# Three of four gate quarters of an adaLN layer as row products on VectorE

## The chip, the cores and the metric

The kernel runs on all 8 cores of one Trainium2 chip, one program per core. Each core keeps 128 of the 1024 tokens as its own: it computes the keys, values and latents of all tokens and the output rows of its own. The metric is the device time in microseconds of the slowest core.

## The reference

One decoder layer in float32: a combined input projection feeds eight stick-breaking heads and four latent-attention heads; their normed outputs go through one output projection; a SwiGLU feed-forward follows. Both halves are modulated by vectors made from a conditioning vector `c`:

```
mod = silu(c) @ w_ada + b_ada
shift1, scale1, gate1, shift2, scale2, gate2 = split(mod, 6)
x = x + gate1 * (mixed @ w_out)
x = x + gate2 * ffn
```

Only the two gates matter here. Each is a row of 1024 numbers, the sum over 1024 elements of silu(c) times a row of weights, needed by every token. The kernel makes them in four quarters of 512 columns: quarters 0 and 1 are gate1, 2 and 3 are gate2.

## The kernel before

Five engine queues are written out by hand as one block each (sync, gpsimd, scalar, vector, tensor), every engine runs its queue in order, and counted semaphores join them. Matrix products keep float32 accuracy by splitting each operand into a high and a low part: ScalarE (ACT) makes the high part of a weight chunk, VectorE (DVE) the low part (`split(i)`, L583 and L948), and TensorE (PE) does three products per tile (`three`, L1460 to L1462).

In order of time on PE: keys (to 87 us), values (`v_mm`, to 131), queries and the query latents cq (`q_mm`), with `modulation_columns` (L1578) inside, the latents of the own four token blocks (a loop over eight k steps, with a turn of `q_sb` at step 3 and of `cqn` at step 7), then `latents(4)` to `latents(7)` between stick-breaking scores and the steps called `side`. A side step is a piece of work on PE (`side`, L1672 on) whose result ACT or DVE takes out of a PSUM bank (`side` on either engine); the lists `PE_SIDES`, `ACT_SIDES` and `DVE_SIDES` hold their order, which the semaphore counts are read from, and `evacuated` makes PE wait until a bank is empty.

The four gate quarters are side steps. For quarter n, SP loads four pieces of 512 KB (two rows of 128 x 512 each, `load_gate`, L411). PE multiplies the eight weight tiles by silu(c) in four column groups, two tiles each (`"g"`, L1683); ACT copies the result to `g_row` (L733); PE adds up the groups and spreads the sum to all partitions (`"gs"`, L1686); DVE adds it to the bias in `gates` (L1217). Quarters 0, 1 and 2 stand among the stick-breaking heads; quarter 3 is made after the output projection.

The bias goes from `gate_bias` to `gates` in one load of 1 MB behind the first quarter's pieces (L419). The modulation of the second norm uses the other way of making such a sum: `ada2_step` (L1056 on) adds weight rows times silu(c) on DVE into `acc2`, from a ring of four buffers, and `modulation_columns` adds up the partitions on PE.

On DVE the stretch between values and latents holds the odd work: value copies (L1131), split(7) and split(8), the second modulation (L1136, L1138), the copy of `cq` (L1140), split(9), the mean square of cq, the low query part `QPL` (L1146), `cqn` (L1148), split(10), the low part `cqTL` (L1152), then `low_out` (L1157), the copies of the latents that free PE's banks.

Of the kernel before, what the change touches and what calls it, by code (L numbers as in the profile page):

```python
# [17 lines left out]
P = 128  # L18
# [50 lines left out]
GATE_PIECES = [(172, 176, 180, 184), (124, 140, 128, 144), (132, 148, 112, 184), (120, 100, 104, 92)]  # L69
# [14 lines left out]
PE_SIDES = [("qup", 0), ("ckT", 0), ("ckT", 1), ("g", 0), ("kv", 0), ("gs", 0), ("kv", 1), ("kv", 2), ("g", 1), ("qup", 1), ("ckT", 2), ("gs", 1), ("kv", 3), ("ckT", 3), ("g", 2), ("kv", 4), ("kv", 5), ("kv", 6), ("kv", 7), ("qTn", 0), ("gs", 2), ("krT", 0), ("krT", 1), ("qTr", 0), ("g", 3), ("gs", 3)]  # L84
ACT_SIDES = [("qup", 0), ("ckT", 0), ("ckT", 1), ("g", 0), ("kv", 0), ("kv", 1), ("kv", 2), ("g", 1), ("qup", 1), ("ckT", 2), ("kv", 3), ("ckT", 3), ("g", 2), ("kv", 4), ("kv", 5), ("kv", 6), ("kv", 7), ("qTn", 0), ("krT", 0), ("krT", 1), ("qTr", 0), ("g", 3)]
DVE_SIDES = [("ckT", 0), ("ckT", 1), ("gs", 0), ("gs", 1), ("ckT", 2), ("ckT", 3), ("gs", 2), ("qTn", 0), ("krT", 0), ("krT", 1), ("qTr", 0), ("gs", 3)]
SQUARE_ORDER = [("kv", 0), ("kv", 1), ("kv", 2), ("qup", 0), ("qup", 1), ("kv", 3), ("kv", 4), ("kv", 5), ("kv", 6), ("kv", 7)]
SIDE_BANK = {("ckT", 0): 4, ("ckT", 1): 0, ("kv", 0): 0, ("kv", 2): 0, ("qup", 1): 2, ("ckT", 2): 0, ("kv", 3): 2, ("kv", 4): 0, ("kv", 6): 0, ("qTn", 0): 2, ("gs", 2): 4, ("krT", 0): 0, ("krT", 1): 0, ("qTr", 0): 4, ("g", 3): 0, ("gs", 3): 1}
# [52 lines left out]
def build(nc, io):  # L141
# [60 lines left out]
    gate_w = [[at(f"gate_w{n}{g}", [P, 2, BANK], F32, GATE_PIECES[n][g]) for g in range(4)] for n in range(4)]  # L202
    g_row = [at("g_row0", [P, BANK], F32, 170), at("g_row1", [P, BANK], F32, 118)]
# [78 lines left out]
    def pair(b):  # L282
# [6 lines left out]
        cq_copied q_copied v_mm v_even v_odd e_mm low_sq low_copied a2_done turn_mm qp_h qp_l cqn_done cqT_h cqT_l low_done kr_done gate_mm gate_v side_mm  # L289
# [6 lines left out]
    ada2_in = [ctx.enter_context(nc.semaphore(f"ada2_in{k}")) for k in range(4)]  # L296
    gate_w_in = [ctx.enter_context(nc.semaphore(f"gate_w_in{n}")) for n in range(2)]
# [53 lines left out]
    def _(sp):  # L351
# [13 lines left out]
        def load_ada2(s):  # L365
            if s >= 4:
                sp.wait_ge(sem["ada2_acc"], s - 3)
            else:

                sp.wait_ge(sem["ada_mm"], 5 + s // 2)  # L370
            sp.dma_start(ada2[s % 4][:], io["ada2"][s]).then_inc(ada2_in[s % 4], 16)
# [37 lines left out]
        for i in range(I_Q + 1, I_QUP + 1):  # L409
            load_early(i)  # L410

        def load_gate(n, pieces):
            for g in pieces:
                sp.dma_start(gate_w[n][g][:].rearrange("p r n -> p (r n)"), io["ada_g"][4 * n + g]).then_inc(gate_w_in[n % 2], 16)

        sp.wait_ge(sem["gate_mm"], 1)
# [4 lines left out]
        sp.wait_ge(sem["s_qk"], 2)  # L421
        load_gate(1, range(4))
        load_early(I_UK + 1)
        sp.wait_ge(sem["s_qk"], 3)
        sp.wait_ge(sem["side_mm"], side_mm_count(("g", 0)))
        load_gate(2, range(4))
        load_early(I_UV)

        def load_late(j):
            s = j % NR  # L430
            if j >= NR:
                sp.wait_ge(sem["pe_late"], j - NR + 1)
# [17 lines left out]
            sp.dma_start(draw[s][:], io[name][n]).then_inc(d_in[s], 16)  # L450

        for j in range(N_LATE):
            load_late(j)
            if j == 3:
                sp.wait_ge(sem["m_tr"], MH)
                load_gate(3, range(4))
                sp.wait_ge(sem["ck_l"], 1)
                sp.dma_start(xq[:], io["xq"]).then_inc(sem["xq_in"], 16)
# [111 lines left out]
    def _(act):  # L570
# [100 lines left out]
        A(junk[0][:, 0:QR], cq[:], ACT.Square, accum_out=ssx[:, SS_CQ:SS_CQ + 1]).then_inc(sem["cq_sq"], 1)  # L671
# [25 lines left out]
        def low_squares(m):  # L697

            act.wait_ge(sem["low_copied"], m + 1)
            for n, c in ((0, slice(0, KVR)), (1, slice(KVR, LOW))):  # L700
                act.wait_ge(sem["cq_sq"], 1)
# [12 lines left out]
        def side(what, g):  # L714
# [9 lines left out]
            elif what == "qTn":  # L724
                A(QNH[:], four(b), ACT.Copy).then_inc(sem["side_a"], 1)
            elif what == "qTr":
                A(QR1[:], four(b), ACT.Copy).then_inc(sem["side_a"], 1)
            elif what == "krT":
                A(KRH[:, BANK * g:BANK * (g + 1)], b, ACT.Copy).then_inc(sem["side_a"], 1)
            elif what == "g":  # L730
                if g:
                    act.wait_ge(sem["side_mm"], side_mm_count(("gs", g - 1)))
                A(g_row[g // 3][:], b, ACT.Copy).then_inc(sem["side_a"], 1)  # L733
            else:
                A(kn[:, g, :], b, ACT.Copy).then_inc(sem["side_a"], 1)
# [81 lines left out]
        side("g", 0)  # L817
# [15 lines left out]
        side("g", 1)  # L833
# [11 lines left out]
        side("g", 2)  # L845
# [88 lines left out]
    def _(dve):  # L934
# [119 lines left out]
        def ada2_step(s):  # L1054

            k, c = divmod(s, 2)  # L1056
            dve.wait_ge(ada2_in[s % 4], 16 * (s // 4 + 1))
# [69 lines left out]
        split(6)  # L1127
        for m in range(0, NT, 2):
# [20 lines left out]
        split(10)  # L1149
        dve.wait_ge(sem["cqT_h"], 3)  # L1150
# [52 lines left out]
        def side(what, g):  # L1203
            item = what, g
            if what == "gs":
                dve.wait_ge(sem["side_mm"], side_mm_count(item))
                dve.wait_ge(sem["gates_in"], 16)
            else:
                dve.wait_ge(sem["side_a"], side_a_count(item))
# [5 lines left out]
            elif what == "gs":  # L1215
                c = slice(BANK * (g % 2), BANK * (g % 2 + 1))
                V.tensor_tensor(gates[:, g // 2, c], b, gates[:, g // 2, c], ALU.add).then_inc(sem["side_v"], 1)  # L1217
# [104 lines left out]
        side("gs", 0)  # L1322
# [8 lines left out]
        side("gs", 1)  # L1331
# [15 lines left out]
        side("gs", 2)  # L1347
# [79 lines left out]
        for u in range(N_UNIT):  # L1427
# [8 lines left out]
            if u == 1:  # L1436
                side("gs", 3)
# [14 lines left out]
    def _(pe):  # L1452
# [143 lines left out]

        def mask_own_block(bank, kind):
# [30 lines left out]
        for kt in range(KD):  # L1628
            if kt == 3:
# [40 lines left out]
        def side(what, g):  # L1670
# [6 lines left out]
            elif what == "g":  # L1677

                pe.wait_ge(gate_w_in[g % 2], 64 * (g // 2 + 1))
                for r in range(2):  # L1680
                    for q in range(4):
                        k = 2 * q + r
                        last = mm(ps[32 * q:32 * q + 32, b, :], silu_c[:, k:k + 1].broadcast_to([P, 32]), gate_w[g][q][:, r, :], start=(r == 0), stop=(r == 1))  # L1683
            elif what == "gs":
                pe.wait_ge(sem["side_a"], side_a_count(("g", g)))
                last = mm(ps[:, b, :], per_group[:, 0:1].broadcast_to([P, P]), g_row[g // 3][:], start=True, stop=True)  # L1686
# [151 lines left out]
        side("g", 0)  # L1838
# [4 lines left out]
        evacuated("g", 0)  # L1843
        side("gs", 0)
# [5 lines left out]
        evacuated("gs", 0)  # L1850
# [7 lines left out]
        side("g", 1)  # L1858
# [4 lines left out]
        evacuated("g", 1)  # L1863
        side("gs", 1)
        evacuated("qup", 1)
        side("kv", 3)
        evacuated("gs", 1)
# [7 lines left out]
        side("g", 2)  # L1875
# [3 lines left out]
        evacuated("g", 2)  # L1879
# [10 lines left out]
        side("gs", 2)  # L1890
# [3 lines left out]
        evacuated("gs", 2)  # L1894
# [168 lines left out]
```

## Time and profile before

| | us |
|---|---|
| median of 3 runs | 388.21 (388.12 to 388.93) |
| profiled execution, whole | 388.79 |
| its span, slowest core (core 2) | 387.0 |
| spans of the 8 cores | 383.7 to 387.0 |
| PE busy | 352.0 (91%) |
| DVE busy | 277.2 (72%) |
| ACT busy | 203.3 (53%) |
| POOL busy | 43.6 (11%) |

The profile is of one execution on its slowest core; times are microseconds from the first instruction. The 1.8 us between the span and the whole time lie outside the core's first and last instruction. Shares of the whole span hide the stages: in the stage table of the profile an engine can be full in one stretch and half idle in the next. A row of a timeline gives the start, the length, the engine, the line, what is written and read, how many, and in brackets the idle time of the engine before it and who ended it.

### The profile page before, as it was taken

The numbers are of one execution on the slowest core, as the hardware profiler recorded it, in microseconds if no ns is written. First come the engines' busy times: TensorE is split into PE (matmuls) and PEld (weight loads), VectorE is DVE, ScalarE is ACT, GpSimd is POOL, SyncE is SP. The second block draws the span as 40 slices with busy tenths as digits, with TensorE's granted clock in tenths as the row PEclk, the third lists the DMA queues.
The fourth block names the chain that finished last, engine by engine and source line by source line (L and its number), as shares of the span: only waits on it lengthen the run. The fifth ranks groups of instructions, "written<-read, shape, count | busy, mean of one in ns | idle before, by whom it ended". The sixth has DMA issues, their size and how long they took to land.

```text
span 387.0 us, 5118 instructions; the slowest of 8 cores (383.7 to 387.0 us)
## 1 busy us (share of the span) xinstructions
PE 352.0 (91%) x2021; PEld 287.1 (74%) x2021; DVE 277.2 (72%) x310; ACT 203.3 (53%) x252; POOL 43.6 (11%) x41
## 2 busy tenths in 40 slices
PE   0689988999999999999996979989969999999995
PEld 0456666888888899999674858889837888888884
DVE  0474766959884422469999974786868898898982
ACT  3231614434023413138885766777677678777850
POOL 2000001000000000010499250130000000000000
PEclk9999989999999988999999989999999999999999
DMA  6999932965944060821551052066999999999931
GB/s 165 341 340 340 335 129 85 292 234 160 286 134 167 4 196 2 278 103 61 219 217 56 0 218 109 8 216 236 307 323 339 351 333 347 350 345 344 339 133 54
DMA packets 16455, 82.18 MB, mean 212 GB/s; under 512 B 2096, under 2 KB 2224, under 8 KB 10032
## 3 DMA queue, kind: packets, MB, share of 16 engines
q1 hardware_dynamic: 16432, 81.86, 62.9%
q8 instruction: 16, 0.26, 0.3%
q14 instruction: 7, 0.06, 0.0%
HBM read 81.33 MB, written 0.52 MB: 211 GB/s over the span
## 4 chain that ended last, share of the span: by engine, by line
PE 70%; DVE 12%; DMA 6%; issue 5%; ACT 3%; SPq 2%; POOLq 0%; POOL 0%; DVEq 0%; ACTq 0%
PE ps L1460 19%; PE ps L1462 18%; PE ps L1461 18%; DMA ada<-ada 4%; PE ps L1456 4%; DVE left L1195 3%; PE ps L1592 3%; DMA x_in<-xT 2%; PE ps L1468 1%; SPq L357 1%; PE ps L1578 1%; PE ps L1497 1%; DVE beta L1201 1%; PE ps L1615 1%; PE ps L1474 1%
## 5 line engine op out<-in xcount | busy, mean ns | idle before, releaser
L952 DVE TENSOR_TENSOR dL<-draw,dH 128x2048 fp32r<-128x2048 f32 x36 | 81.0, 2288 | 9.7 <-ACT dH L593 9.5
L593 ACT ACTIVATE dH<-draw 128x2048 fp32r<-128x2048 f32 x36 | 67.3, 1916 | 3.0 <-DMA draw<-down 1.6
L1460 PE MATMUL ps<-WH,hH 128*128 128x512 f32 (+1 forms) x128 | 45.2, 353 | 0.5 <-DVE low L1157 0.5
L1461 PE MATMUL ps<-WL,hH 128*128 128x512 f32 (+1 forms) x128 | 44.8, 350 | 0.0
L1462 PE MATMUL ps<-WH,hL 128*128 128x512 f32 (+1 forms) x128 | 44.7, 349 | 0.0
L490 POOL TENSOR_TENSOR rms<-ms,nhalf 128x1 f32<-128x1 f32 (+3 forms) x12 | 16.6, 1390 | 209.8 <-DVE ms L960 201.9
L1460 PE MATMUL ps<-dH,h2H 128*128 128x512 f32 x88 | 35.6, 405 | 1.6 <-DVE h2L L1419 1.6
L1462 PE MATMUL ps<-dH,h2L 128*128 128x512 f32 x88 | 34.4, 391 | 0.0
L1461 PE MATMUL ps<-dL,h2H 128*128 128x512 f32 x88 | 34.3, 390 | 0.0
L948 DVE TENSOR_TENSOR WL<-raw,WH 128x1792 fp32r<-128x1792 f32 (+4 forms) x13 | 23.5, 1808 | 12.2 <-ACT WH L583 12.1
L1460 PE MATMUL ps<-hH,WH 128*128 128x512 f32 x64 | 26.7, 418 | 1.1 <-DVE hL L1011 1.0
L1460 PEld LDWEIGHTS ps<-WH,hH 128*128 128x128 f32 x128 | 24.2, 189 | 3.3 <-DVE low L1157 0.8
L1461 PEld LDWEIGHTS ps<-WL,hH 128*128 128x128 f32 x128 | 24.2, 189 | 2.5
L1462 PEld LDWEIGHTS ps<-WH,hL 128*128 128x128 f32 x128 | 24.2, 189 | 2.5
L1462 PE MATMUL ps<-hH,WL 128*128 128x512 f32 x64 | 25.7, 402 | 0.0
L1461 PE MATMUL ps<-hL,WH 128*128 128x512 f32 x64 | 25.6, 401 | 0.0
L583 ACT ACTIVATE WH<-raw 128x1792 fp32r<-128x1792 f32 (+4 forms) x13 | 19.4, 1498 | 11.4 <-DMA raw<-w_e 4.5
L619 ACT ACTIVATE hH<-x_in,mod 128x512 fp32r<-128x512 f32 x16 | 11.4, 721 | 26.3 <-DVE x_in L1005 26.3
L1195 DVE TENSOR_TENSOR_SCAN left<-omb 128x1023 f32<-128x1023 f32 x8 | 19.9, 2481 | 3.6 <-ACT omb L685 3.6
L1460 PEld LDWEIGHTS ps<-dH,h2H 128*128 128x128 f32 x88 | 16.5, 188 | 5.4 <-DVE dL L952 1.3
L1462 PEld LDWEIGHTS ps<-dH,h2L 128*128 128x128 f32 x88 | 16.5, 188 | 3.5
L1461 PEld LDWEIGHTS ps<-dL,h2H 128*128 128x128 f32 x88 | 16.6, 188 | 3.4 <-issue 0.2
(269 smaller groups left out, 753.4 us busy)
## 6 DMA issues: line engine op xcount, KB each, us to landing
draw<-gu SPq DMA_DIRECT2D x22, 1024.0 KB, 11.1
draw<-down SPq DMA_DIRECT2D x11, 1024.0 KB, 12.9
ada<-ada SPq DMA_DIRECT2D x8, 1024.0 KB, 12.5
ada<-ada SPq DMA_DIRECT2D x16, 512.0 KB, 6.3
gate_w<-ada_g SPq DMA_DIRECT2D x16, 512.0 KB, 6.9
x_in<-xT SPq DMA_DIRECT2D x8, 512.0 KB, 9.9
draw<-wout SPq DMA_DIRECT2D x4, 1024.0 KB, 5.9
raw<-w_q SPq DMA_DIRECT2D x4, 896.0 KB, 8.1
```

Of the source, the lines that this page charges most:

```text
L490: G.tensor_tensor(rms[:, row, at0:at0 + n], ms[:, row, at0:at0 + n], nhalf[:, 0:n], ALU.pow).then_inc(sem["pow_done"], 1)
L583: A(WH[s][:, 0:width(i)], raw[s][:, 0:width(i)], ACT.Copy).then_inc(sem["w_h"], 1)
L593: A(late_high(j)[:], draw[j % NR][:], ACT.Copy).then_inc(sem["d_h"], 1)
L619: A(hH[:, hf, j, :], x_in[:, j, c], ACT.Identity, bias=mod1[:, j:j + 1]).then_inc(sem["hH_done"], 1)
L948: V.tensor_tensor(WL[s][:, 0:width(i)], raw[s][:, 0:width(i)], WH[s][:, 0:width(i)], ALU.subtract).then_inc(sem["w_l"], 1)
L952: V.tensor_tensor(dL[j % NR][:], draw[j % NR][:], late_high(j)[:], ALU.subtract).then_inc(sem["d_l"], 1)
L1195: V.tensor_tensor_scan(l[:, 1:S], x[:, 0:S - 1], x[:, 0:S - 1], 1.0, ALU.mult, ALU.bypass).then_inc(sem["s_scan"], 1)
L1456: return nc.tensor.transpose(out, src, ident[:])
L1460: mm(out, lhs[0], rhs[0], start=first, stop=False, skip_group_check=shared)
L1461: mm(out, lhs[0], rhs[1], start=False, stop=False, skip_group_check=shared)
L1462: return mm(out, lhs[1], rhs[0], start=False, stop=last, skip_group_check=shared)
L1592: last = mm(ps[:, b, 0:c.stop - c.start], l, w[:, kt % 2, c], start=(kt == 0 and k == 0), stop=(kt == KD - 1 and k == 2))
```

## The change

Quarters 0 to 2 leave the side steps. Their 12 pieces of 512 KB go through a ring of four buffers (`gate_ring`, in the order `GATE_RING`); homes 0 and 1 lie in the raw slot of the second value chunk, home 2 in `acc2`, home 3 in the raw slot of a query chunk. DVE multiplies each piece's two rows by silu(c) and adds them up in `gate_sum` (`gate_rows`), 24 operations among the work between values and latents. PE adds up the partitions and spreads the sum with one product by a matrix of ones per quarter (`gate_spread`): at k step 3 and k step 7 of the latents' loop and before `latents(4)`. DVE adds it to the bias (`gate_add`) before the latents are copied, after `low_out(3)` and after the first latent means. The products `"g"` and `"gs"` of these quarters, their ACT copies and PE's waits for them fall away. SP issues the ring's loads between the chunks w_e and w_qup and before the gate bias. Quarter 3 stays as it is. ACT's square of cq gets a buffer of its own, `low_squares` waits for gate_spread(0), and the second output chunk's load no longer waits for a gate step.

The diff, cut to its core:

```diff
-GATE_PIECES = [(172, 176, 180, 184), (124, 140, 128, 144), (132, 148, 112, 184), (120, 100, 104, 92)]
+GATE_PIECES = (120, 100, 104, 92)
+GATE_SUM_KB = (9.9375, 25, 172)
+GATE_RING_KB = (188, 192, 176, 180)
+GATE_RING = [0, 1, 0, 1, 0, 1, 2, 0, 1, 3, 0, 2]
...
-        for i in range(I_Q + 1, I_QUP + 1):
+        for i in range(I_Q + 1, I_E):
             load_early(i)
...
+        def load_gate_rows(n):
+
+            s = GATE_RING[n]
+            if s in GATE_RING[:n]:
+                last = max(k for k in range(n) if GATE_RING[k] == s)
+                sp.wait_ge(sem["gate_acc"], 2 * (last + 1))
+            elif s < 2:
+                sp.wait_ge(sem["v_mm"], NT)
+            elif s == 2:
+                sp.wait_ge(sem["gate_mm"], 1)
+            else:
+                sp.wait_ge(sem["q_mm"], 1)
+            sp.dma_start(gate_ring[s][:].rearrange("p r n -> p (r n)"), io["ada_g"][n]).then_inc(rows_in[s], 16)
+
+        load_gate_rows(0)
+        load_gate_rows(1)
+        load_early(I_E)
+        load_gate_rows(2)
+        load_early(I_E + 1)
+        load_gate_rows(3)
+        load_early(I_QUP)
+        for n in range(4, len(GATE_RING)):
+            load_gate_rows(n)
+
         sp.wait_ge(sem["turn_mm"], 1)
-        load_gate(0, range(4))
         sp.dma_start(gates[:], io["gate_bias"]).then_inc(sem["gates_in"], 16)
...
+        def gate_rows(n):
+
+            g = n // 4
+            dve.wait_ge(rows_in[GATE_RING[n]], 16 * (N_ADA2 // 4 + GATE_RING[:n + 1].count(GATE_RING[n])))
+            for r in range(2):
+                k = 2 * (n % 4) + r
+                w, a = gate_ring[GATE_RING[n]][:, r, :], gate_sum[g]
+                if k == 0:
+                    V.tensor_scalar(a[:], w, silu_c[:, 0:1], None, ALU.mult).then_inc(sem["gate_acc"], 1)
+                else:
+                    dve.wait_ge(sem["gate_acc"], 8 * g + k)
+                    V.scalar_tensor_tensor(a[:], w, silu_c[:, k:k + 1], a[:], ALU.mult, ALU.add).then_inc(sem["gate_acc"], 1)
...
+        gate_rows(0)
         split(7)
+        gate_rows(1)
         split(8)
+        gate_rows(2)
+        gate_rows(3)
...
+        gate_rows(4)
+        gate_rows(5)
+        gate_rows(6)
         dve.wait_ge(sem["q_mm"], 1)
         V.tensor_copy(cq[:], ps[:, 1, 0:QR]).then_inc(sem["cq_copied"], 1)
+        gate_rows(7)
         split(9)
...
+        gate_rows(8)
+        gate_rows(9)
         dve.wait_ge(sem["qp_h"], 1)
...
         split(10)
+        gate_rows(10)
+        gate_add(0)
+        gate_rows(11)
         dve.wait_ge(sem["cqT_h"], 3)
...
         for m in range(4):
             low_out(m)
+        gate_add(1)
         low_squares()
         low_sums()
         low_means(0)
+        gate_add(2)
...
+        def gate_spread(g):
+
+            pe.wait_ge(sem["gate_acc"], 8 * (g + 1))
+            pe.wait_ge(*((sem["cq_copied"], 1), (sem["gate_v"], 1), (sem["qp_l"], 1))[g])
+            mm(ps[:, side_bank(("gs", g)), :], ones[:], gate_sum[g][:], start=True, stop=True).then_inc(sem["side_mm"], 1)
...
                 last.then_inc(sem["turn_mm"], 1)
+                gate_spread(0)
             elif kt == KD - 1:
+                gate_spread(1)
                 pe.wait_ge(sem["cqn_done"], 1)
...
+        gate_spread(2)
         latents(4)
+        evacuated("gs", 0)
         stick_scores(0)
-        pe.wait_ge(sem["gate_v"], 1)
+        evacuated("gs", 1)
         side("qup", 0)
         latents(5)
+        evacuated("gs", 2)
         latents(6)
```

## Rows read from the trace of the kernel before

**Rows 1.** Stage table: stretch; length, busy us (count) by engine; clock, DMA share, GB/s.

```profile
131.40:162.80 31.40, 31.40 (x184) 29.78 (x182) 9.35 (x14) 8.46 (x12) 0.55 (x1) 0.89 0.41 123
172.10:224.90 52.80, 49.22 (x377) 37.26 (x378) 50.82 (x51) 39.59 (x65) 25.87 (x15) 1.00 0.29 109
```

**Rows 2.** Timeline of PE from the queries to latents(4).

```profile
131.36 0.56 PE L1592 MATMUL ps<-WH,hH 128*128 128x512 f32 x2
...
138.67 4.41 PE L1578 MATMUL ps<-ones,acc 128*128 128x1 f32 x32
...
153.47 0.39 PE L1460 MATMUL ps<-WH,hH 128*128 128x320 f32 x1
...
155.31 0.31 PE L1460 MATMUL ps<-WH,hH 128*128 128x320 f32 x1
...
163.35 0.42 PE L1460 MATMUL ps<-WH,hH 128*128 128x320 f32 x1 [0.52 <-DVE low L1157]
```

**Rows 3.** Stage table of DVE alone (length, busy), then its timeline.

```profile
131.60:162.00 30.40, 8.38 (x11) 0.89 0.40 119
...
147.80 0.56 DVE L1140 COPY cq<-ps 128x384 f32<-128x384 f32 x1 [4.32 <-PE ps L1592]
150.21 1.49 DVE L948 TENSOR_TENSOR WL<-raw,WH 128x1280 fp32r<-128x1280 f32 x1 [1.85 <-ACT WH L583]
...
154.38 0.69 DVE L1146 TENSOR_TENSOR QPL<-ps,QPH 128x512 fp32r<-128x512 f32 x1 [2.61 <-ACT QPH L675]
...
155.43 1.36 DVE L948 TENSOR_TENSOR WL<-raw,WH 128x1152 fp32r<-128x1152 f32 x1
162.03 0.87 DVE L1152 SCALAR_TENSOR_TENSOR cqTL<-ps,cols,cqTH 128x128 fp32r<-128x128 f32 x3 [5.24 <-ACT cqTH L679]
```

**Rows 4.** Chain that ended last: start, length, what (a "g", a "gs").

```profile
184.81 1.90 PE ps L1683 x16
...
295.10 0.86 PE ps L1686 x2
```

**Rows 5.** Timeline of DVE, two operations of 512 columns from SBUF.

```profile
104.58 0.43 DVE L1104 TENSOR_SCALAR turns<-turns 128x512 f32<-128x512 f32 x1
...
107.77 1.42 DVE L1110 SCALAR_TENSOR_TENSOR ang<-turns,ang 128x512 f32<-128x512 f32 x2
```

**Rows 6.** DMA issues: count, KB each, us to landing; third, the second gate group.

```profile
raw<-w_uv SPq DMA_DIRECT2D x1, 512.0 KB, 3.2
...
raw<-w_e SPq DMA_DIRECT2D x1, 640.0 KB, 4.3
...
DMA to landing us min/median/max: 5.3/7.0/8.8
...
gates<-gate_bias SPq DMA_DIRECT2D x1, 1024.0 KB, 10.6
```

**Rows 7.** Timeline of DVE from the first scan to the keys.

```profile
172.12 2.29 DVE L1195 TENSOR_TENSOR_SCAN left<-omb 128x1023 f32<-128x1023 f32 x1 [3.63 <-ACT omb L685]
...
188.19 0.17 DVE L1178 TENSOR_SCALAR ms<-ssx 128x4 f32<-128x4 f32 x1 [0.48 <-ACT junk L705]
...
192.04 0.68 DVE L1217 TENSOR_TENSOR gates<-ps,gates 128x512 f32<-128x512 f32 x1
...
206.64 0.67 DVE L1217 TENSOR_TENSOR gates<-ps,gates 128x512 f32<-128x512 f32 x1
...
227.62 0.69 DVE L1219 TENSOR_TENSOR QNL<-ps,QNH 128x512 fp32r<-128x512 f32 x1 [0.51 <-ACT QNH L725]
```

**Rows 8.** Timeline of POOL, two of its roots.

```profile
188.65 3.58 POOL L490 TENSOR_TENSOR rms<-ms,nhalf 128x8 f32<-128x8 f32 x1 [18.82 <-DVE ms L960]
...
210.27 3.89 POOL L490 TENSOR_TENSOR rms<-ms,nhalf 128x4 f32<-128x4 f32 x2 [0.17 <-DVE ms L960]
```

**Rows 9.** Timeline of PE at ckT(3); stage table, columns as in rows 1.

```profile
207.37 0.66 PE L1456 MATMUL ps<-ident,low 128*128 128x128 f32 x4 [2.11 <-DVE gates L1217]
...
230.00:232.00 2.00, 2.00 (x12) 2.00 (x11) 1.37 (x2) 0.60 (x1) 0.42 (x1) 0.51 0.29 123
```

More of the change, by code:

```diff
@@ L201, in build @@
     acc2 = at("acc2", [P, 2 * D], F32, 172)
-    gate_w = [[at(f"gate_w{n}{g}", [P, 2, BANK], F32, GATE_PIECES[n][g]) for g in range(4)] for n in range(4)]
-    g_row = [at("g_row0", [P, BANK], F32, 170), at("g_row1", [P, BANK], F32, 118)]
+    gate_w = [at(f"gate_w{g}", [P, 2, BANK], F32, GATE_PIECES[g]) for g in range(4)]
+    gate_ring = [at(f"gate_ring{s}", [P, 2, BANK], F32, kb) for s, kb in enumerate(GATE_RING_KB)]
+    gate_sum = [at(f"gate_sum{g}", [P, BANK], F32, kb) for g, kb in enumerate(GATE_SUM_KB)]
+    g_row = at("g_row", [P, BANK], F32, 118)
+    cq_junk = at("cq_junk", [P, QR], F32, 168.5)
     KH = at("KH", [P, 4, S], F32R, 124)
@@ L295, in build @@
     ada1_in = [ctx.enter_context(nc.semaphore(f"ada1_in{k}")) for k in range(KD)]
-    ada2_in = [ctx.enter_context(nc.semaphore(f"ada2_in{k}")) for k in range(4)]
-    gate_w_in = [ctx.enter_context(nc.semaphore(f"gate_w_in{n}")) for n in range(2)]
+    rows_in = [ctx.enter_context(nc.semaphore(f"rows_in{k}")) for k in range(4)]
     w_in = [ctx.enter_context(nc.semaphore(f"w_in{k}")) for k in range(6)]
@@ L370, in load_ada2 @@
                 sp.wait_ge(sem["ada_mm"], 5 + s // 2)
-            sp.dma_start(ada2[s % 4][:], io["ada2"][s]).then_inc(ada2_in[s % 4], 16)
+            sp.dma_start(ada2[s % 4][:], io["ada2"][s]).then_inc(rows_in[s % 4], 16)
         def load_early(i):
@@ L455, in _ @@
                 sp.wait_ge(sem["m_tr"], MH)
-                load_gate(3, range(4))
+                for g in range(4):
+                    sp.dma_start(gate_w[g][:].rearrange("p r n -> p (r n)"), io["ada_g"][12 + g]).then_inc(sem["gate_w_in"], 16)
                 sp.wait_ge(sem["ck_l"], 1)
@@ L670, in _ @@
         act.wait_ge(sem["cq_copied"], 1)
-        A(junk[0][:, 0:QR], cq[:], ACT.Square, accum_out=ssx[:, SS_CQ:SS_CQ + 1]).then_inc(sem["cq_sq"], 1)
+        A(cq_junk[:], cq[:], ACT.Square, accum_out=ssx[:, SS_CQ:SS_CQ + 1]).then_inc(sem["cq_sq"], 1)
         split(9)
@@ L700, in low_squares @@
             for n, c in ((0, slice(0, KVR)), (1, slice(KVR, LOW))):
-                act.wait_ge(sem["cq_sq"], 1)
+                act.wait_ge(sem["side_mm"], side_mm_count(("gs", 0)))
                 if m > 4 or n:
@@ L730, in side @@
             elif what == "g":
-                if g:
-                    act.wait_ge(sem["side_mm"], side_mm_count(("gs", g - 1)))
-                A(g_row[g // 3][:], b, ACT.Copy).then_inc(sem["side_a"], 1)
+                A(g_row[:], b, ACT.Copy).then_inc(sem["side_a"], 1)
             else:
@@ L844, in _ @@
         stick_beta(6)
-        side("g", 2)
         stick_copy(4)
@@ L1056, in ada2_step @@
             k, c = divmod(s, 2)
-            dve.wait_ge(ada2_in[s % 4], 16 * (s // 4 + 1))
+            dve.wait_ge(rows_in[s % 4], 16 * (s // 4 + 1))
             a = acc2[:, D * c:D * (c + 1)]
@@ L1127, in _, with gate_add @@
         split(6)
+        def gate_rows(n):
[9 more added lines that the diff above has]
+                    V.scalar_tensor_tensor(a[:], w, silu_c[:, k:k + 1], a[:], ALU.mult, ALU.add).then_inc(sem["gate_acc"], 1)
+        def gate_add(g):
+            c = slice(BANK * (g % 2), BANK * (g % 2 + 1))
+            dve.wait_ge(sem["side_mm"], side_mm_count(("gs", g)))
+            dve.wait_ge(sem["gates_in"], 16)
+            V.tensor_tensor(gates[:, g // 2, c], ps[:, side_bank(("gs", g)), :], gates[:, g // 2, c], ALU.add).then_inc(sem["side_v"], 1)
         for m in range(0, NT, 2):
@@ L1204, in side @@
             item = what, g
[L1205 to L1209, printed above, removed]
+            dve.wait_ge(sem["side_a"], side_a_count(item))
             b = ps[:, side_bank(item), :]
@@ L1436, in _ @@
             if u == 1:
-                side("gs", 3)
+                gate_add(3)
         for j in range(J_DOWN + 2, N_LATE):
@@ L1677, in side @@
             elif what == "g":
-                pe.wait_ge(gate_w_in[g % 2], 64 * (g // 2 + 1))
+                pe.wait_ge(sem["gate_w_in"], 64)
                 for r in range(2):
@@ L1682, in side @@
                         k = 2 * q + r
-                        last = mm(ps[32 * q:32 * q + 32, b, :], silu_c[:, k:k + 1].broadcast_to([P, 32]), gate_w[g][q][:, r, :], start=(r == 0), stop=(r == 1))
+                        last = mm(ps[32 * q:32 * q + 32, b, :], silu_c[:, k:k + 1].broadcast_to([P, 32]), gate_w[q][:, r, :], start=(r == 0), stop=(r == 1))
             elif what == "gs":
                 pe.wait_ge(sem["side_a"], side_a_count(("g", g)))
-                last = mm(ps[:, b, :], per_group[:, 0:1].broadcast_to([P, P]), g_row[g // 3][:], start=True, stop=True)
+                last = mm(ps[:, b, :], per_group[:, 0:1].broadcast_to([P, P]), g_row[:], start=True, stop=True)
             elif what == "ckT":
```

43 lines of the change are left out of this document (6 added, 37 removed).

## The prediction, made before the changed kernel was run

> **What bounds the kernel now.** I read the stage table first, at two stretches. In 131.4 to 162.8 us (the end of the values, then the queries and the first latents) PE has no idle time at all and DVE works 9.35 of 31.4 us; in 172.1 to 224.9 (stick-breaking heads beside the gate rows and the keys) it is the other way round: DVE works 50.82 of 52.8 us, PE has gaps [rows 1]. The timeline of PE then gives the fixed points of the first stretch: values end and queries begin at 131.4, the modulation columns end at 143.1, the latents' fourth k step runs from 153.5 to 155.3, and latents(4) starts at 163.35 after a gap of 0.52 us for DVE's low_out(0) [rows 2]. The timeline of DVE shows the room: beside its 8.38 us of work 22.0 us of idle time lie between 131.6 and 162.0, cut into pieces, the largest of them before cq and cqTL [rows 3]. So the change takes work from PE and DVE where DVE decides, and puts work on PE where PE decides and on DVE where DVE has room.
>
> **PE, taken away and added.** A quarter's "g" holds PE 1.9 us and its "gs" 0.86 us, so three quarters free 3 x 2.76 = 8.3 us of PE between 184 and 223; three gate_spreads, each one f32 128x512 product of the same kind as "gs", cost 3 x 0.86 = 2.6 us [rows 4]. Two of them stand inside the latents' k loop, where PE has no gap to put them in, the third right behind it, where 0.52 us of gap exists [rows 2]. With everything else on time, latents(4) starts 2.6 - 0.5 = 2.1 us later. That is the floor of the cost.
>
> **DVE, added.** 12 pieces of two row products of 128x512 each. A scalar_tensor_tensor of that size from SBUF, each waiting for the one before, takes 0.71 us (two in 1.42), a tensor_scalar 0.43 us [rows 5]. A piece is 1.42 us, the first of a quarter 1.14, together 9 x 1.42 + 3 x 1.14 = 16.2 us, against 22.0 us of idle time. It fits in sum; the question is whether the pieces arrive in time, since DVE runs its queue in order and split(7), split(8), cq, split(9), QPL, cqn and split(10) now stand behind pieces.
>
> **The ring.** Homes 0 and 1 are the values' raw slot, so no piece is asked for before 131.5, and the first seven pieces but one use only these two homes. Each trip is: products done, SP issues, landing, products. The trace has a landing of 512 KB alone in 3.2 us (w_uv), the quickest of the second group of four gate pieces in 5.3, and 640 KB in 4.3 us in the very stretch in question (w_e) [rows 6]. Bounds: 3.2 and 5.3 us; I take 4.3, because one or two transfers will be in flight here, as when w_e was loaded, and the other SP loads (w_e, w_qup) go between. With 0.1 us from event to issue:
> - pieces 0 and 1 issued at 131.6 and 132.0, landed 135.9 and 136.3. Piece 0 done 137.05, split(7) 139.05 (PE wants it at 143.1: hidden), piece 1 done 140.45, split(8) 141.95 (wanted when the queries end, 147.8: hidden).
> - piece 2 issued 137.15, landed 141.45, done 143.35; piece 3 issued 140.55, landed 144.85, done 146.25; piece 4 issued 143.45, landed 147.75, done 148.9; piece 5 issued 146.35, landed 150.65, done 152.05; piece 6 (third home) done 153.45.
> - Only now the cq copy, at 153.5 instead of 147.8 [rows 3]. gate_spread(0) waits for it (bank 1): PE is there at 153.5, so 0.6 us are lost. Behind cq_sq ACT splits chunk 9; in the trace split(9) starts on DVE 2.4 us after the cq copy does and takes 1.5 [rows 3]: 156.1, done 157.55. PE wants it after gate_spread(0) and the fourth k step, at 153.5 + 0.6 + 0.86 + 1.8 = 156.7: another 0.9 us lost.
> - pieces 7, 8, 9, with QPL, cqn and split(10) at the 2.4 us that they take from 154.38 on [rows 3], bring DVE to 162.65, piece 10 to 164.05. cqn is done at 161.3; its turn, just before the loop's last k step, comes later.
> - the gate bias is now issued behind pieces 10 and 11, at 156.2. It took 10.6 us behind 2 MB [rows 6]; behind 1 MB I estimate 8, so it lands at 164.2, gate_add(0) ends at 164.85, piece 11 at 166.25, cqTL at 167.05, low_out(0) at 167.5.
> - PE ends the latents' loop at 157.6 + 7.5 + 0.86 = 166.0, does gate_spread(2) until 167.2 and then waits for low_out(0): latents(4) at 167.55 instead of 163.35. **Cost: 4.2 us.**
>
> The same walk with 3.2 us gives only the floor, 2.1 us (split(9) is ready, the bias lands before it is wanted); with 5.3 us the cq copy slips to 156.5, the bias lands at 168, and latents(4) starts 8.2 us late. The Trainium skill, page "SBUF — State Buffer", section "The DMA setup-cost knee", puts a transfer at a fixed 2 us plus its bytes at 436 GB/s and asks for large ones; for 512 KB that makes an estimate of 3.2 us, so by that rule the sum would be the floor. The trace agrees for one transfer alone (w_uv, 3.2 us) and has 4.3 to 5.3 us with others in flight [rows 6], so the walk goes by those.
>
> **The other added waits.** PE waits for gate_add(0), (1), (2) ahead of scores(0), qup(0) and latents(6); DVE has done them before low_out(0), after low_out(3) and after low_means(0). gate_add(1) and (2), 0.6 us each, lie in the 3.6 us in which DVE waits for the first omb [rows 7]. Both at nothing; if that cover went, 1.2 us. SP's later orders (w_uk and on) wait for PE, not for the queue. The late stage keeps its order.
>
> **What comes back after 172.** DVE decides there, so only its own queue counts. low_means(1) waits 0.48 us for ACT's squares, which stand behind the copy of the first gate row: that goes. The gate adds at 192.04 and 206.64 took 0.68 and 0.67 us, some 0.6 of queue each, since neighbours overlap: they go too. The third gives nothing, because DVE then waits 0.51 us for ACT's QNH anyway [rows 7]. Against the full 1.7 us stands POOL: its root for latents_normed(1) ends at 192.23, just when the first add started, and its chain up to the queries' root at 210.27 has 0.17 us of idle time left [rows 8], so it follows low_means(1) only by 0.48 + 0.17 = 0.65 us, and latent_queries waits for that root. Bounds 0.5 and 1.7, I take 1.0, the middle. PE's own gaps, such as the 2.11 us at 207.37 for the second gate add, open elsewhere, since scores(3) and its omb come before DVE asks for them [rows 9].
>
> From 230 on the chain of waits is mostly PE's own queue, and every later load hangs on it, so the shift is carried to the end. Forecast: 388.2 + 4.2 - 1.0 = **391.4 us**; the profiled execution (span 387.0, whole 388.8) would become 390.2 and 392.0. Its whole time lies 0.6 above the median of 388.2.
>
> **Rivals.**
> 1. *The homes turn faster.* Landing as w_uv, 3.2 us: +2.1 - 1.0 to 1.7, that is 388.6 to 389.3. For it: DMA engines are 0.41 busy in this stretch [rows 1]. Against: the eight cores ask for the same pieces at the same moment, and w_e took 4.3 there.
> 2. *They turn more slowly.* 5.3 us as for a group: +8.2 - 0.5, 395.9. PE would then stand still for over 3 us waiting for cq. A half clock may follow: in 230 to 232, after PE's last waits for DVE, the granted clock was 0.51, the lower of its two levels [rows 9]. The Trainium skill, "TensorE: Matmul & The Clock Gate", section "HAM oscillation — how this bites in real kernels", says that PE left waiting starts again throttled; no term of mine includes that.
> 3. *Faster: PE's relief decides after 172.* If DVE is full there only because PE and ACT feed it late, the 8.3 us let the stage close up: the 0.48, three adds at 0.6 and the PE gap of 2.11 before ckT(3), 4.4 us in all. With the floor of 2.1 that gives 385.9. It decides from the point where the stage gives back more than the first stretch loses. Against: DVE's 96% [rows 1].
>
> **Chances.** Forecast 0.56, rival 1 0.15, rival 2 0.19, rival 3 0.10. The forecast's own range, landings of 4.0 to 4.7 us, is 389.5 to 393.5. For 8 in 10 I leave out rival 3 and the far end of rival 2: 388.8 to 395.5. A difference under 0.2% (0.8 us) can hardly be told from none here: slower 0.81 (forecast, rival 2, part of 1), same 0.08, faster 0.11.
>
> **What would show it.** After: PE's first gate_spread starts behind a gap of about half a microsecond, the fifth k step behind another; the cq copy stands after 152; gate pieces land in 4 to 4.6 us; latents(4) starts 3 to 5 us late against the end of the values; from there to the last key sums DVE takes about 1 us less. The prediction is wrong if pieces land in about 3 us, if the cq copy is on time, or if the stage after 172 shrinks by more than 2 us.

## The result, and the profile after

The changed kernel took 404.62 us in the median of four runs (400.05 to 410.19), the kernel before 388.57 beside it. Two of the four were disturbed on one die and are left out, as are all such executions below (where too few remain, no interval or no ratio is given), so the **ratio is 1.0301, 95% interval 1.0271 to 1.0331**: some 399.9 us against 388.2, where 391.4 was forecast. The profiled execution took 400.2 us, its span 398.1 on core 1, the slowest.

From the page of after: first busy time and share of the span, then the chain's shares by engine and by line, then the costliest group of the new products (count, busy us and mean ns, idle time before it and what ended that), and last the ring's issues (KB each, median us from issue to landing).

```profile
PE 346.1 (87%) x1973; PEld 285.7 (72%) x1973; DVE 293.8 (74%) x334; ACT 201.1 (51%) x249; POOL 43.7 (11%) x41
...
PE 61%; DVE 15%; DMA 12%; issue 5%; ACT 3%; SPq 2%; POOL 1%; POOLq 0%; DVEq 0%; ACTq 0%
...
L1153 DVE SCALAR_TENSOR_TENSOR gate_sum<-gate_ring,silu_c,gate_sum 128x512 f32<-128x512 f32 x21 | 15.8, 750 | 6.7 <-DMA gate_ring<-ada_g 6.1
...
gate_ring<-ada_g SPq DMA_DIRECT2D x12, 512.0 KB, 5.8
```

The ring's loads now stand in the chain, and a piece takes 5.8 us to land on this core (5.4 in the median of the eight cores' medians; a trip, below, is the time from issue to landing). Where that falls, the timeline of PE on core 1 shows, from the end of the q turns to latents(4) (start, us, what; idle time before it and what ended that):

```profile
151.84 0.60 PE L1494 MATMUL ps<-ident,q_sb 128*128 128x128 f32 x4
...
160.47 2.04 PE L1639 MATMUL ps<-gate_sum,ones 128*128 128x512 f32 x2 [8.02 <-DVE cq L1180]
161.52 1.25 PE L1498 MATMUL ps<-WH,hH 128*128 128x320 f32 x1
162.58 0.47 PE L1499 MATMUL ps<-WL,hH 128*128 128x320 f32 x1
...
174.06 1.02 PE L1639 MATMUL ps<-gate_sum,ones 128*128 128x512 f32 x2
174.74 0.49 PE L1498 MATMUL ps<-WH,hH 128*128 128x320 f32 x1
```

PE stands still for 8.02 us before the first spread, where 0.6 was forecast and where the kernel before had no gap at all [rows 2]. Core 1 is the extreme: on the other seven cores this stop is 2.42 to 5.34 us, and the median of the eight is 4.38, that of core 7:

```profile
158.52 2.05 PE L1639 MATMUL ps<-gate_sum,ones 128*128 128x512 f32 x2 [4.38 <-DVE cq L1180]
```

What PE waited for on core 1 is in the chain of waits of the same stretch (start, us, what):

```profile
133.41 4.61 DMA gate_ring<-ada_g
138.05 0.50 DVE gate_sum L1150
138.57 0.75 DVE gate_sum L1153
139.38 1.79 issue
141.18 0.76 DVE gate_sum L1153
141.96 0.76 DVE gate_sum L1153
142.74 5.86 DMA gate_ring<-ada_g
148.62 0.76 DVE gate_sum L1153
149.41 0.76 DVE gate_sum L1153
150.19 6.46 DMA gate_ring<-ada_g
156.67 0.76 DVE gate_sum L1153
157.45 0.76 DVE gate_sum L1153
158.32 0.76 DVE gate_sum L1153
159.10 0.75 DVE gate_sum L1153
159.85 0.48 DVE cq L1180
160.47 2.04 PE ps L1639 x2
```

Three trips of the ring, 4.61, 5.86 and 6.46 us, stand one behind the other: that of piece 0, then those of pieces 3 and 5, which are issued when the products of the piece before them in their home are done. Behind them comes the cq copy. The stage table of after (columns as in [rows 1]) shows what the stop does to the clock:

```profile
133.00:146.00 13.00, 13.00 (x80) 11.95 (x79) 6.76 (x8) 3.55 (x3) 0.00 (x0) 1.00 0.76 230
...
152.40:160.40 8.00, 0.04 (x1) 0.00 (x0) 4.47 (x8) 0.04 (x1) 0.00 (x0) 0.72 0.61 167
160.40:164.00 3.60, 3.53 (x9) 2.53 (x10) 3.17 (x5) 3.27 (x5) 0.20 (x1) 0.50 0.99 320
164.00:168.00 4.00, 4.00 (x22) 4.00 (x21) 3.83 (x7) 0.00 (x0) 0.52 (x1) 0.72 1.00 327
```

After it PE runs 3.6 us at a granted clock of 0.50, the lower of its two levels (1.2 GHz), and the next 4.0 at 0.72 in the mean: 3.6 x 0.50 + 4.0 x 0.28 = 2.9 us of work lost on this core. On core 0, where the stop is 2.42 us, the granted clock from 152.4 to 168 is 1.00.

To compare runs whose chips grant different clocks I take four marks from DVE's timeline on every core: the end of the values' last copy, the first scan, the last key sums and KNL, the first low part of the keys. Medians of the eight cores:

| | values to first scan | scan to key sums | key sums to KNL | KNL to the first output |
|---|---|---|---|---|
| before | 38.9 | 54.2 | 8.5 | 146.9 |
| after | 48.4 | 53.3 | 9.2 | 146.9 |

So 9.5 us are lost between the values and the first scan, 0.9 comes back where DVE decides, 0.7 goes again behind the keys, and from there nothing changes.

### The profile page after: what moved, and what is told of

Read it like the earlier page. It is cut to its first block, busy times and chain, and to the rows that moved or that the text cites. A ratio compares the mean times of both kernels' runs of the same rounds, so it can differ in the third digit from the quotient of the medians.

```text
span 398.1 us, 5047 instructions; the slowest of 8 cores (392.3 to 398.1 us)
## 1 busy us (share of the span) xinstructions
PE 346.1 (87%) x1973; PEld 285.7 (72%) x1973; DVE 293.8 (74%) x334; ACT 201.1 (51%) x249; POOL 43.7 (11%) x41
## 4 chain that ended last, share of the span: by engine, by line
PE 61%; DVE 15%; DMA 12%; issue 5%; ACT 3%; SPq 2%; POOL 1%; POOLq 0%; DVEq 0%; ACTq 0%
PE ps L1498 18%; PE ps L1500 17%; PE ps L1499 17%; DMA gate_ring<-ada_g 4%; DMA ada<-ada 4%; DMA x_in<-xT 4%; DVE left L1241 4%; PE ps L1494 3%; DVE beta L1247 2%; DVE gate_sum L1153 2%; POOL rms L509 1%; SPq L364 1%; PE ps L1639 1%; DVE sq_sum L1032 1%; DVE ssx L1268 1%
## 5 line engine op out<-in xcount | busy, mean ns | idle before, releaser
L1498 PE MATMUL ps<-WH,hH 128*128 128x512 f32 (+1 forms) x128 | 46.6, 364 | 0.0
L1498 PEld LDWEIGHTS ps<-WH,hH 128*128 128x128 f32 x128 | 24.8, 194 | 3.5 <-issue 0.5
L1499 PEld LDWEIGHTS ps<-WL,hH 128*128 128x128 f32 x128 | 24.8, 193 | 3.0 <-issue 0.5
L1241 DVE TENSOR_TENSOR_SCAN left<-omb 128x1023 f32<-128x1023 f32 x8 | 19.2, 2395 | 2.7 <-ACT omb L704 2.7
L1153 DVE SCALAR_TENSOR_TENSOR gate_sum<-gate_ring,silu_c,gate_sum 128x512 f32<-128x512 f32 x21 | 15.8, 750 | 6.7 <-DMA gate_ring<-ada_g 6.1
```

What stands on the lines that cost most here:

```text
L1153: V.scalar_tensor_tensor(a[:], w, silu_c[:, k:k + 1], a[:], ALU.mult, ALU.add).then_inc(sem["gate_acc"], 1)
L1241: V.tensor_tensor_scan(l[:, 1:S], x[:, 0:S - 1], x[:, 0:S - 1], 1.0, ALU.mult, ALU.bypass).then_inc(sem["s_scan"], 1)
L1498: mm(out, lhs[0], rhs[0], start=first, stop=False, skip_group_check=shared)
L1499: mm(out, lhs[0], rhs[1], start=False, stop=False, skip_group_check=shared)
```

## The experiments

**First group.** The theories were: A, the trips of the ring set when DVE reaches the cq copy; B, the place of the copy in DVE's queue, with the half clock that follows; C, the products are too much work for DVE. And the prediction's rival 3, PE's relief. These runs, and those of the second group, fell on chips that grant about 0.90 of the clock, where the kernel before takes 407.5 and 409.4 us, so whole times are compared as ratios to it.

*The copy of cq, split(9) and the mean square ahead of pieces 4 to 9:*

```diff
-        gate_rows(4)
-        gate_rows(5)
-        gate_rows(6)
         dve.wait_ge(sem["q_mm"], 1)
         V.tensor_copy(cq[:], ps[:, 1, 0:QR]).then_inc(sem["cq_copied"], 1)
-        gate_rows(7)
         split(9)
         ...
+        gate_rows(4)
+        gate_rows(5)
+        gate_rows(6)
+        gate_rows(7)
         gate_rows(8)
```

> The copy of cq, split(9) and the mean square of cq stand ahead of pieces 4 to 9 in VectorE's queue; all else as in the changed kernel. Theory A (the ring's trips, 5 to 7 us each where I took 4.3, set when VectorE reaches the latents): PE's wait of 8 us before gate_spread(0) shrinks to under 2 us, but low_out(0) comes at the same time within 1.5 us, so the wait moves to gate_spread(2) or low_out, and the time stays at 398 to 401 us. Theory B (the cost is the place of the cq copy in the queue and the half clock that follows PE's wait): 391 to 394 us.

Measured: 1.032 (1.029 to 1.035), no better than the 1.030 of the first chip; the changed kernel itself was not run on this chip. The timeline of PE (core 4):

```profile
158.89 1.02 PE L1639 MATMUL ps<-gate_sum,ones 128*128 128x512 f32 x2
...
171.59 0.90 PE L1494 MATMUL ps<-ident,cqn 128*128 128x128 f32 x3 [3.26 <-DVE cqn L1191]
...
178.22 2.08 PE L1639 MATMUL ps<-gate_sum,ones 128*128 128x512 f32 x2 [2.53 <-DVE gate_sum L1153]
```

The stop before the first spread is gone, and 3.26 us before cqn's turn and 2.53 before the third spread have taken its place. The pieces are late wherever DVE meets them: B falls.

*Ten of the twelve loads left out; the products read homes 0 and 1 again:*

```diff
-        load_gate_rows(2)
...
-        for n in range(4, len(GATE_RING)):
-            load_gate_rows(n)
...
-                w, a = gate_ring[GATE_RING[n]][:, r, :], gate_sum[g]
+                w, a = gate_ring[n % 2][:, r, :], gate_sum[g]
```

> Ten of the twelve loads are left out: the row products read homes 0 and 1 again and again, so three quarters of the gates are wrong; every product, spread and add stays. Theory A: without trips only the spreads' floor is left, 2.1 us less the 0.85 us that the stage after the first scan gave back in the two traces: 389 to 390.5 us. Theory C (16 to 18 us of products are too much for VectorE in this stretch, whatever the loads do): 394 us or more. Theory B: cq still stands behind pieces 4 to 6, so 3 us or more of wait stay at gate_spread(0): 392 us or more.

Measured: 1.009 (1.005 to 1.0129), and PE has no listed wait between the values and latents(4). The ratio lies above what A expected (389 to 390.5 us are 1.002 to 1.006) and below C's 394 us (1.015); against B speaks the missing wait rather than the ratio. Run again on a third chip:

> The kernel whose ring is loaded once: ten of the twelve loads are left out and the products read the first two homes again, so the gate values of three quarters are not those of the reference. It gave 1.009 on a chip that granted about 0.90 of the clock, where the changed kernel gives 1.021; the question is what it gives beside the changed kernel's 1.030 of the first chip. Theory A (the trips set the loss): no stop of TensorE over 1 us at the first spread, from the end of the values to the first scan 42 to 44 us instead of 46 to 50, ratio 1.006 to 1.012. Rival (on a chip at full clock the queue of products itself is too long for VectorE): a stop of over 3 us stays, and the ratio is 1.018 or more.

That chip too granted about 0.9, so the question of the full clock stayed open, and it gives no ratio; in the profiled execution the first spread comes without a wait on seven of the eight cores (0.67 us on the other), and the stage from the values to the first scan takes 42.3 us, as the 42.4 of the first time.

*As before, and of the 24 products only the first of each quarter:*

```diff
-            for r in range(2):
+            for r in range(1 if n % 4 == 0 else 0):
...
```

> As the run without reloads, and of the 24 products only the first of each quarter is left. Theory A: the products were hidden, so the same as the run without reloads within 0.5 us, 389 to 390 us. Theory C: at least 3 us less than that run.

Measured: 1.0065 (1.004 to 1.0089). The 21 products left out here cost 0.0025 (1.0 us), less than the intervals and than the 3 us that C asked for: C falls.

*Quarters 0 to 2 left out whole*, loads, products, spreads and adds:

```diff
-        gate_rows(0)
...
-                gate_spread(0)
...
-        gate_add(1)
```

> Quarters 0 to 2 are left out whole (loads, products, spreads, adds): their gates hold the bias alone. What is left is what the removal of the old steps gives back. My sum: 0.5 to 1.7 us, so 386.5 to 387.7 us; the two traces showed 0.85 us between the first scan and the last key sums. The rival that PE's relief of 8.3 us closes up the stage after 172 us: 384 us or less. The difference to the run with first products alone is the price of three spreads and adds: 2.1 us by my sum, 0 if PE can place them free.

Measured: 1.0013 (0.9986 to 1.004). PE has 8.3 us less to do than in the kernel before, DVE three adds less, and the time is the same: rival 3, which asked for 384 us or less (0.989), falls. My own 386.5 to 387.7 us (0.996 to 0.999) meets the interval only at its edge. Against the run above, 0.005 (2.1 us) is the price of the three spreads and adds; the two intervals touch, so its size is rough. The run also bounds what any better ring could win: next to nothing.

**Second group**, on one chip, the changed kernel with them.

> The changed kernel as it is, on the same chip as the other runs of this group, as their measure. Every theory expects the ratio of the first result, 1.027 to 1.033, and a stop of TensorE of 7 to 8 us at the first spread.

Measured: 1.021 (1.0192 to 1.0229), a stop of 4.14 us on the slowest core, both below what I expected. For the stop, the 7 to 8 us expected were those of one core: the median of the eight is 4.29 us here and was 4.38 on the first chip. Why the ratio is smaller here no run shows.

*Half-size pieces:* only a piece's first row is loaded and used for both products.

```diff
-            sp.dma_start(gate_ring[s][:].rearrange("p r n -> p (r n)"), io["ada_g"][n]).then_inc(rows_in[s], 16)
+            sp.dma_start(gate_ring[s][:, 0, :], io["ada_g"][n][:, 0:BANK]).then_inc(rows_in[s], 16)
...
```

> Of each of the twelve pieces only the first row of weights is loaded (256 KB instead of 512 KB), and both products of the piece read it; so the gate values of three quarters are not those of the reference, while waits, homes and products keep their number and order. Theory A1 (a trip is long because of its bytes, moved by eight cores at once): the median trip falls from 5.8 us to 3.4 to 4.2 us, the copy of cq comes before 155, TensorE's stop at the first spread falls to 2 to 4 us, and the ratio to 1.010 to 1.017. Theory A2 (a trip is long by a fixed time from issue to landing, whatever its bytes): the median trip stays above 5.2 us and the ratio at 1.025 or more.

From its page, and from its timeline of PE:

```profile
gate_ring<-ada_g SPq DMA_DIRECT2D x12, 256.0 KB, 4.2
```

```profile
161.90 1.10 PE L1639 MATMUL ps<-gate_sum,ones 128*128 128x512 f32 x2 [2.23 <-DVE cq L1180]
```

Measured: 1.0105 (1.007 to 1.0141). A1 holds: on the slowest cores, half the bytes take 4.2 us instead of 5.7 and the stop is 2.23 us instead of 4.14; in the medians of the eight cores it is 3.6 us instead of 5.4, and a stop of 0.40 us instead of 4.29. The copy of cq comes at 161, since the values end at 138 on this chip, a shift that my "before 155" had not reckoned with; against the end of the values it is 21.0 us instead of 24.8.

*A fifth home*, at the third sum's place; pieces 4 to 6 go to homes that come free with the modulation's matmuls and the queries:

```diff
-GATE_SUM_KB = (9.9375, 25, 172)
-GATE_RING_KB = (188, 192, 176, 180)
-GATE_RING = [0, 1, 0, 1, 0, 1, 2, 0, 1, 3, 0, 2]
+GATE_SUM_KB = (9.9375, 25, 184)
+GATE_RING_KB = (188, 192, 176, 180, 172)
+GATE_RING = [0, 1, 0, 1, 2, 4, 3, 0, 1, 2, 4, 3]
...
```

> A fifth home for the ring (where the third sum lay; that sum moves to a free place), and pieces 4, 5 and 6 go to homes that come free when the second modulation's matmuls end, at about 144, rather than into homes 0 and 1 after their products. Nothing else moves. Theory T (the turn of a home, products then trip, sets when VectorE reaches the copy of cq): pieces 4 and 5 are issued 3 to 6 us earlier, the copy of cq comes 3 to 5 us earlier (154 to 157 against 159.8), and the ratio is 1.017 to 1.024. Rival R (the bytes in flight set it: more pieces in flight only share the same rate): the median trip rises to 7 us or more, the copy of cq moves by under 1.5 us and the ratio is 1.026 or more.

Measured: 1.016 (1.0112 to 1.0208). Its page has the median trip of the slowest core at 6.2 us (6.5 in the median of the eight, against 5.4):

```profile
gate_ring<-ada_g SPq DMA_DIRECT2D x12, 512.0 KB, 6.2
```

Neither theory holds whole. The copy comes only 0.9 us earlier (23.9 us behind the values instead of 24.8), as rival R has it; the stage up to the first scan gets 2.7 us shorter, and the ratio lies just below T's lower edge, with an interval that overlaps the changed kernel's. The earlier issue goes with longer trips.

*Five homes and the copy of cq ahead* (the two edits above together):

> The five homes of the run before, and the copy of cq, a split and the mean square put ahead of pieces 4 to 9, as in the run with four homes and the copy ahead, which gave 1.032. Theory T: the pieces are there when VectorE comes to them, neither the copy nor the products hold TensorE by more than 2 us, and the ratio is 1.009 to 1.016, the lower end being what the kernel gave whose pieces were not loaded again. Rival R: the products end no earlier than with four homes, TensorE stops before the third spread or at cqn, and the ratio is 1.025 or more.

Measured: 1.0159 (1.0137 to 1.0181), the same as with five homes alone; on the slowest core the median trip is 6.6 us (6.2 in the median of the eight), and PE waits 0.74 us for cqn and 2.96 for the third sum. Neither edit of the order takes away what half the bytes take away (1.0105).

**Third group**, on a chip at full clock.

> The changed kernel as it is, as the measure of this group. The ratio is 1.019 to 1.033 (it was 1.030 on the first chip and 1.021 on one that granted less clock).

Measured: 399.1 us in one execution, against 388.9 in the mean of four of the kernel before: 1.026, without an interval. Values to first scan 48.5 us.

*w_e and the first half of w_qup not loaded at all* (the splits read what lies there, without a wait for a load):

```diff
         load_gate_rows(1)
-        load_early(I_E)
         load_gate_rows(2)
-        load_early(I_E + 1)
         load_gate_rows(3)
-        load_early(I_QUP)
...
```

> Three loads that SP puts between the ring's pieces are left out (both halves of w_e and the first of w_qup, 1.9 MB); the splits read what lies in their place, so the latents and query heads are not those of the reference, while every product keeps its place and size. Theory S (a piece takes longer because others are in flight with it): pieces 2 and 3 land in 4.5 to 5 us instead of 5.9 to 6.4, the copy of cq comes 1.5 to 3.5 us earlier after the end of the values, and the ratio falls by 0.004 to 0.009 against the run of the changed kernel beside it. Rival F (a piece alone already takes that long): the trips of pieces 2 and 3 stay at 5.7 us or more and the ratio within 0.003.

Measured: 396.5 and 397.2 us, 0.006 less than the changed kernel beside it; values to first scan 45.7 us instead of 48.5. From the DMA issues of two short windows of this kernel (core 1), first piece 2 alone, then pieces 3 and 4:

```profile
gate_ring<-ada_g SPq DMA_DIRECT2D x1, 512.0 KB, 3.4
...
gate_ring<-ada_g SPq DMA_DIRECT2D x2, 512.0 KB, 3.5
```

From the changed kernel beside it (core 0), pieces 2, 3 and 4, a window each:

```profile
gate_ring<-ada_g SPq DMA_DIRECT2D x1, 512.0 KB, 5.0
...
gate_ring<-ada_g SPq DMA_DIRECT2D x1, 512.0 KB, 4.5
...
gate_ring<-ada_g SPq DMA_DIRECT2D x1, 512.0 KB, 4.7
```

And from that of the first result, in order of issue, piece 0, the first w_e, piece 2, the second w_e, piece 3 and the bias:

```profile
gate_ring<-ada_g SPq DMA_DIRECT2D x1, 512.0 KB, 4.6
...
raw<-w_e SPq DMA_DIRECT2D x1, 640.0 KB, 5.7
...
gate_ring<-ada_g SPq DMA_DIRECT2D x1, 512.0 KB, 6.4
...
raw<-w_e SPq DMA_DIRECT2D x1, 640.0 KB, 7.6
...
gate_ring<-ada_g SPq DMA_DIRECT2D x1, 512.0 KB, 5.9
...
gates<-gate_bias SPq DMA_DIRECT2D x1, 1024.0 KB, 8.6
```

S holds: without the w_e chunks beside them pieces 2 and 3 land in 3.1 to 3.4 us on all eight cores, sooner than S asked, with them in 4.5 to 7.5 in the kernel beside it, and the copy of cq comes 22.1 us behind the values instead of 24.4. The ring's own pieces slow each other too: pieces 0 and 1, issued 0.4 us apart, take 5.0 and 5.9 us on core 1 without any w_e.

> The kernel before, for a profile on this chip. Every theory expects a ratio of 1 within 0.3%, values that end at the same time as in the changed kernel (within 0.5 us in the median of the cores), and no stop of TensorE of over 1 us between the queries and latents(4).

Measured: one execution of 405.1 us, which gives no ratio. On six of its cores the values end at 130.5 to 132.1 us (on the other two at 141 and 143), in the changed kernel on this chip at 130.2 to 131.4 (one core 133.3). No stop of PE between the queries and latents(4) is over 0.6 us. On the six, values to first scan takes 38.9 us (median), against 48.5 in the changed kernel: 9.6 us, as the 9.5 of the first result. The first result had the values end 1.1 us later after the change than before it (median of the cores); this pair doesn't show that again.

The stage from the values to the first scan puts the terms side by side. The upper rows are chips at about 0.90 of the clock (the first four one chip, the next four another), the lower two the chip at full clock. Trips are each core's median, and of these the median of the eight:

| kernel | ratio | median trip, us | values to first scan, us |
|---|---|---|---|
| no quarters 0 to 2 | 1.001 | none | 40.3 |
| first products only | 1.007 | one load | 42.2 |
| no reload | 1.009 | one load | 42.4 |
| copy ahead | 1.032 | 5.6 | 51.6 |
| half pieces | 1.011 | 3.6 | 44.1 |
| five homes | 1.016 | 6.5 | 46.9 |
| five homes, copy ahead | 1.016 | 6.2 | 47.0 |
| changed kernel | 1.021 | 5.4 | 49.6 |
| no w_e loads, full clock | 1.021 | 4.7 | 45.7 |
| changed kernel, full clock | 1.026 | 5.3 | 48.5 |

Of the 9.3 us between the first row and the changed kernel, 1.9 are spreads and adds, 0.2 are products, and **7.2 go with the reloads**, which are the trips. The two ends of that last step come from two chips; the kernel without reloads took 42.4 us on one and 42.3 on a third.

## Why the prediction was wrong

**The step that failed** is the landing in "The ring": "I take 4.3, because one or two transfers will be in flight here, as when w_e was loaded". Three trips stand in the chain, and on the slowest core they took 4.61 + 5.86 + 6.46 = 16.9 us instead of 12.9: 4.0 us. The trace of before could not show what the change itself puts in flight: pieces behind one another, w_e and w_qup between them, and these slow each other, as the run without w_e shows and w_e itself, 5.7 and 7.6 us where it had 4.3 [rows 6]. The row that was nearer lay in the same group: 5.3 to 8.8 us for four pieces issued together, which I kept for a rival.

**A second step was the base.** The walk counts from core 2, the slowest before. Its granted clock was 0.82 in the mean from 133 to 146 (stage table, columns as in [rows 1]), where core 1 of the changed kernel has 1.00:

```profile
133.00:146.00 13.00, 13.00 (x69) 12.00 (x68) 3.86 (x4) 2.11 (x2) 0.00 (x0) 0.82 0.49 147
```

That is a difference of two cores, not of the two kernels: in the medians of the eight cores PE reaches the place of the first spread 20.8 us behind the first queries' matmul before and after. From the same mark the cq copy starts at 15.1 us before and 24.3 after, and latents(4) at 30.4 and 39.8: the 9.4 us that are lost are the 9.2 by which the copy comes later. On core 2 latents(4) came at 32.0 before, so the forecast's 36.2 looked 4.2 us late; against the median it is 5.8. On the median core the three trips add up to 14.6 us, 1.7 over the forecast (12.8 to 17.0 over the cores), and the copy is 2.1 us later than forecast; the full 4.0 and 4.4 belong to the slowest core.

For that core, walked again with the measured numbers, against core 2 before, each from the end of the values (first queries' matmul at 131.36 before, 133.22 after):
- the cq copy starts at 26.55 us (159.77), forecast 153.5 - 131.36 = 22.1: 4.4 late, the 4.0 of the trips and about 0.4 of products, nine that the chain passes at 0.76 us instead of 0.71 [rows 5];
- PE reaches the first spread at 152.45, 19.2 us, 2.9 earlier than forecast (the clock of the two cores), and waits for the copy all the same. The stop is 0.6 + 4.4 + 2.9 = 7.9 us, measured 8.02;
- from the copy to latents(4) it takes 174.74 - 159.77 = 14.97 us, forecast 14.05: 0.9 more. Forecast were waits for split(9) and the bias; what came was a half clock, which made PE late enough that neither wait was left on this core. (On core 0, without the half clock, 0.68 us for split(9) and 1.65 before the third spread are left.)

Together 4.2 + 4.4 + 0.9 = 9.5 us, and latents(4) does come 174.74 - 133.22 - (163.35 - 131.36) = 9.5 us late.

**The half clock** was named in rival 2 and given no price. The Trainium skill, "TensorE: Matmul & The Clock Gate", section "HAM oscillation — how this bites in real kernels", says that PE left waiting starts again throttled; the trace agrees, 0.50 behind the stop. The 2.9 us of work that it cost core 1 are not on top of all else here, as they take the place of the waits forecast there.

**Rival 2 was the right mechanism.** With 5.3 us it gave 8.2 us for this stretch and 395.9 us. The trips in the chain were 5.6 us in the mean on the slowest core (4.9 on the median one) and the stretch cost 9.5. Its chance, 0.19, was set too low, and the range ended inside it.

**The Trainium skill's rule**, "SBUF — State Buffer", section "The DMA setup-cost knee", makes an estimate of 3.2 us for 512 KB. The runs agree for a piece with little beside it (3.4 and 3.5 us) and not for the ring as it runs (4.6 to 6.5 in the chain).

**What was right.**
- The floor: three spreads less the gap, 2.1 us. The run with the first products against the one with no quarters: 1.9 us of stage, 0.005 of the time, with intervals that touch.
- DVE's 16.2 us of products fit: measured 15.8 + 1.5 = 17.3 us, worth 0.0025.
- The size with about the landing assumed: half pieces, which land in 3.6 us (4.2 on the slowest core), cost 44.1 - 40.3 = 3.8 us of stage, where the walk gave 2.1 for 3.2 us and 4.2 for 4.3 (two chips, and a slower clock).
- What comes back after 172: 54.2 to 53.3 us, 0.9 where 1.0 was taken. PE's relief gives nothing beyond it, against rival 3.
- PE's waits for gate_add(0) to (2) ahead of scores(0), qup(0) and latents(6): none is listed.

**A term that was not in the sum** is the 0.7 us behind the key sums. In the kernel before PE had gaps of 1.32 and 1.53 us there, the first for the third gate add, with a turn of beta between them. After, that turn goes ahead and the timeline of PE has one gap; the stage table (columns as in [rows 1]) has the clock behind it:

```profile
240.40 1.12 PE L1494 MATMUL ps<-ident,krr 128*128 128x128 f32 x4 [6.34 <-DVE KRL L1263]
```

```profile
241.00:243.00 2.00, 2.00 (x11) 2.00 (x10) 1.77 (x2) 0.60 (x1) 0.03 (x1) 0.50 0.00 0
```

PE stood still for 6.34 us, since DVE sets the pace there, and then ran at the lower level, as it did before [rows 9]. On these two cores 0.4 of the 0.7 us is DVE's longer wait for KNH behind those turns, 3.03 us instead of 2.60. No run was made for this gap alone, so that is read from the traces, not shown.

The sum with what was measured: 388.2 + 9.5 - 0.9 + 0.7 = 397.5. The profiled execution took 400.2; the 1.1 us ahead of the change, whose cause is open, and core 1, whose values to first scan took 50.1 us where the median is 48.4, cover the rest.

## What to carry to other kernels

A ring whose homes are refilled only after their products put one full trip behind another on the chain here, three in all, and an engine that runs its queue in order hands that on to everything queued behind the pieces. Price the trip from the row that has as many transfers in flight as the change itself will make, and not from the quiet stretch that it moves into; then walk the chain again with the longest of the bounds, and from the median of the cores as well as from one. Taking 8.3 us of work from an engine that wasn't the bound gave nothing here, and before building such a move one run with the work left out altogether shows the most that it could ever bring.

## What was not expected

- Half the bytes don't halve a trip: 256 KB 3.6 us, 512 KB 5.4, on the same chip and in the same ring (medians of the cores; 4.2 and 5.7 on the slowest). From the medians, an estimate: 1.8 us that don't depend on the bytes and 1.8 us for each 256 KB.
- A fifth home went with longer trips, 6.5 us instead of 5.4 in the median of the cores, and with the copy ahead 6.2.
- The same change cost 3.0% on the first chip, 2.6% (one execution) on another at full clock and 2.1% on one that grants 0.90 of it. That a slower PE waits less does not explain it: the median stop before the first spread is 4.4, 5.3 and 4.3 us, and the stage is 9.5 and 9.6 us longer than in the kernel before on the first two and 9.3 longer than with no quarters on chips at 0.90. The cause stays open.
